# Regrouping squares, taps, one weight load and the delta steps in a hybrid decoder layer

### What is the reference?

```
h = rmsnorm(x);  u = h @ w_in   # conf_val | conf_gate | q k v | z | beta | a
conf = silu(layernorm(depthwise_conv31(conf_val * sigmoid(conf_gate))))
q, k, v = silu(depthwise_conv4(qkv));  q, k = l2norm(q), l2norm(k)
o = gated_delta_rule(q, k, v, g, beta, S0)     # chunked, sequential over chunks
o = rmsnorm_per_head(o) * silu(z)
x = x + concat(conf, o) @ w_out
gate, val = depthwise_conv3(rmsnorm(x) @ w_up)
x = x + (silu(gate) * val) @ w_down
x = x + (p @ w_ple) * sigmoid(x @ w_ple_gate)
y = rmsnorm(x)
```

### What does the change do?

Four things. The squares of the eight q and k channel groups are formed by VectorE right behind their convolution into four buffers instead of two, and TensorE sums them in two clusters of four. The 31 taps are issued in four pieces (8, 8, 8 and 7 taps), with a projection between two pieces, or other units in block 0. The first half of w_out leaves the ring of weights and is loaded into the space of q, k, v once the block's last delta state is done. The count that spaces the delta steps takes in only the up, convolution, down and norm columns, and the factor 1.38 is gone; the output sum of a prompt chunk no longer has a step of its own.

```diff
--- before.py
+++ after.py
@@ -52,7 +52,7 @@
         out += [("wi", b, g) for g in (range(6) if b else (2, 3, 4, 5, 0, 1))]
         if b:
             out += ffn_groups(b - 1)
-        out += [("wo", b, h) for h in range(2)]
+        out += [("wo", b, 1)]
     return out + ffn_groups(LASTB)
 
 
@@ -66,7 +66,7 @@
 
 def mix_cols(u):
 
-    return {"z": 32, "glu": 64, "cconv": 90, "ln": 48}.get(u[0], 4)
+    return {"z": 32, "glu": 64, "cconv": 30, "ln": 48}.get(u[0], 4)
 
 
 def passes(b):
@@ -79,7 +79,9 @@
     yield ("tail", b)
     for k in range(4 if b else 0):
         yield ("glu", b, k)
-    conv = {2 + 4 * p: [("cconv", b, p)] for p in range(passes(b))} if b else {}
+    conv = {g: [("cconv", b, 0, g)] for g in range(4)} if b else {}
+    if b and passes(b) > 1:
+        conv[6] = [("cconv", b, 1, g) for g in range(4)]
     for c in range(16 if b else 12):
         if c < 12:
             yield ("qkv", b, c)
@@ -87,10 +89,12 @@
             yield ("z", b, c - 12)
         if c in (4, 8, 12):
             yield ("qconv", b, c // 4 - 1)
+            for k in range(c - 4, c if c < 12 else 0):
+                yield ("sqv", b, k)
         for u in conv.get(c, ()):
             yield u
-        if 4 < c < 13:
-            yield ("sq", b, c - 5)
+        if c in (7, 11):
+            yield ("sq", b, c // 8)
         if c < 9:
             yield ("coef", b, c)
         if c == 12:
@@ -108,7 +112,6 @@
             yield ("gfin",)
     if b == 0:
         yield ("qconv", b, 2)
-        yield ("sq", b, 7)
         yield ("coef", b, 9)
         yield ("coef", b, 10)
     else:
@@ -121,7 +124,7 @@
 
     out = [("z", b, c) for c in range(4)] + [("glu", b, k) for k in range(4)] + [("histout", b)]
     for p in range(passes(b)):
-        out += [("cconv", b, p)]
+        out += [("cconv", b, p, g) for g in range(4)]
     out += [("ln", b, piece, 0) for piece in range(5)]
     return [(mix_cols(u), [u]) for u in out] + [(40, us) for us in norm_units(b + 1)]
 
@@ -152,8 +155,9 @@
                 yield [("stateso", b, t, h)]
         else:
             yield [("statev", b, t)]
-            yield [("stateo", b, t)]
-        yield [("osum", b, t)]
+            yield [("stateo", b, t), ("osum", b, t)]
+        if t >= npt:
+            yield [("osum", b, t)]
         if t == npt + ns - 1:
             yield [("osq", b, t)]
             yield [("orstd", b, t)]
@@ -255,7 +259,7 @@
             dense = ffn_units(b - 1, norm_units(b + 1) if b < LASTB else [])
         if b:
             steps.remove([("otail", b, nt - 1)])
-        total = sum(cols for cols, us in dense)
+        total = sum(cols for cols, us in dense if not us or us[0][0] not in ("xres", "pt", "normf", "ple", "finsq", "fin") and us[0][-1] != "ple")
         put, done, passed = 0, 0, 0
         whole = sum(3 if us[0][0] in ("statesv", "stateso") else 1 for us in steps)
         for n, us in enumerate(steps):
@@ -263,7 +267,7 @@
                 yield u
             behind = 0
             passed += 3 if us[0][0] in ("statesv", "stateso") else 1
-            while put < len(dense) and (done < total * passed / (whole * (1.38 if b else 1.0)) or n == len(steps) - 1):
+            while put < len(dense) and (done < total * passed / whole or n == len(steps) - 1):
                 for u in dense[put][1]:
                     yield u
                 done += dense[put][0]
@@ -449,13 +453,14 @@
     qkvT = sb("qkvT", [128, 12, 512], BF16)
     szT = sb("szT", [128, 4, 512], BF16)
     qkv_flat = qkvT[:].rearrange("p c n -> p (c n)")
+    wo0 = qkv_flat[:, 0:4096].rearrange("p (k n) -> p k n", n=512)
     hTa_flat = hTa[:].rearrange("p k n -> p (k n)"); mix_flat = mixT[:].rearrange("p k n -> p (k n)")
     cbs = hTf[:].rearrange("p k n -> p (k n)")[:, 0:2432].rearrange("p (k n) -> p k n", k=4)
     hTax = uniS[:, 0:1024].rearrange("p (k n) -> p k n", n=128)
     mixx = hTax
     qkvx = uniS[:, 1024:2560].rearrange("p (k n) -> p k n", n=128)
     szx = uniS[:, 2560:3072].rearrange("p (k n) -> p k n", n=128)
-    sqbx = [uniS[:, 3072 + i * 128:3200 + i * 128] for i in range(2)]
+    sqbx = [uniS[:, at:at + 128] for at in (3072, 3200, 4416, 4544)]
     pTx = uniS[:, 3328:3584].rearrange("p (k n) -> p k n", n=128)
     ptx = uniS[:, 3584:3840]
     x5 = hTa_flat[:, 0:2048].bitcast(F32)
@@ -483,7 +488,7 @@
     small = sb("small", [128, 70])
     ptile4 = sb("ptile4", [128, 4, 256], BF16); pT = sb("pT", [128, 2, 512], BF16)
     tmk = sb("tmk", [128, 4, 128], BF16)
-    sqb = [sb("sqb%d" % i, [128, 512], BF16) for i in range(2)]; ones_b = sb("ones_b", [128, 1], BF16)
+    sqb = [sb("sqb%d" % i, [128, 512], BF16) for i in range(4)]; ones_b = sb("ones_b", [128, 1], BF16)
     gU = sb("gU", [128, 4, 128]); ETm = sb("ETm", [128, 4, 128]); Em = sb("Em", [128, 4, 128])
     A_bf = sb("A_bf", [128, 4, 128], BF16); qkT = sb("qkT", [128, 4, 128], BF16)
     Pm = [sb("Pm%d" % i, [128, 4, 128], BF16) for i in range(2)]
@@ -707,25 +712,25 @@
                     ins = pe.matmul(o[:, 32 + t * 4:36 + t * 4], lhsT=Bsum[v][:], rhs=cf[:, 1, t * 4:(t + 1) * 4], start=True, stop=True)
                 ins.then_inc(*fills("gc", b))
             elif kind == "sq":
-                c = u[2]
-                if c == 0:
+                if u[2] == 0:
                     take("qn", b)
                     banks.held.add(banks.of[("qn", b)][0])
                     if b == 0:
                         pe.wait_ge(*done("c_oneb", 0))
-                pe.wait_ge(*done("sqb", b, c))
-                for t in range(nt):
-                    ins = pe.matmul(bank("qn", b)[:, t * 8 + c:t * 8 + c + 1], lhsT=sqb[c % 2][:, tcols(t)] if t < 4 else sqbx[c % 2], rhs=ones_b[:], start=True, stop=True)
-                if c < 7:
-                    ins.then_inc(*sig("sq_used", b, c))
+                for c in range(u[2] * 4, u[2] * 4 + 4):
+                    pe.wait_ge(*done("sqb", b, c))
+                    for t in range(nt):
+                        ins = pe.matmul(bank("qn", b)[:, t * 8 + c:t * 8 + c + 1], lhsT=sqb[c % 4][:, tcols(t)] if t < 4 else sqbx[c % 4], rhs=ones_b[:], start=True, stop=True)
+                if u[2] == 0:
+                    ins.then_inc(*sig("sq_used", b))
                 else:
                     ins.then_inc(*fills("qn", b))
             elif kind == "cconv":
-                p = u[2]
+                p, g = u[2], u[3]
                 r = 0 if ns else p
                 c0, c1 = rngs(b)[r]
                 n = min(c1, L) - c0
-                if p == 0:
+                if p == 0 and g == 0:
                     pe.wait_ge(*done("dgc", 0))
                     pe.wait_ge(*done("cbp_head", b))
                     for kk in range(4):
@@ -733,12 +738,12 @@
                             pe.wait_ge(*drained("gluv", b, kk, rr))
                     if ns:
                         pe.wait_ge(*done("cbs_in", 0))
-                if not (ns and p):
+                if g == 0 and not (ns and p):
                     for k in range(4):
                         take("cconv", b, k, r)
                     for k in range(4):
                         banks.held.add(banks.of[("cconv", b, k, r)][0])
-                for j in range(CK):
+                for j in range(g * 8, min(g * 8 + 8, CK)):
                     for turn in range(SIDE):
                         for i in range(SIDE):
                             kin = (i + turn) % SIDE
@@ -939,13 +944,16 @@
                     pe.wait_ge(*mixed(b))
                 pe.wait_ge(*drained("ot", b, t))
                 for h in range(2):
-                    if t == 0:
-                        weights(("wo", b, h))
+                    if t == 0 and h:
+                        weights(("wo", b, 1))
+                    elif t == 0:
+                        pe.wait_ge(*done("wo0", b))
                     o = take("wout", b, t, h)
+                    half = wbuf(("wo", b, 1)) if h else wo0
                     for kc in range(8):
-                        ins = pe.matmul(o, lhsT=mix(t * 128, t * 128 + 128)[:, kc, :], rhs=wbuf(("wo", b, h))[:, kc, :], start=kc == 0, stop=kc == 7)
+                        ins = pe.matmul(o, lhsT=mix(t * 128, t * 128 + 128)[:, kc, :], rhs=half[:, kc, :], start=kc == 0, stop=kc == 7)
                     ins.then_inc(*fills("wout", b, t, h))
-                    last_of(("wo", b, h), ("wout", b, t, h))
+                last_of(("wo", b, 1), ("wout", b, t, 1))
             elif kind == "up":
                 i, q = u[2], u[3]
                 if i == 0 and q == 0:
@@ -1091,6 +1099,8 @@
                 for c, r in itertools.product(range(u[2] * 4, u[2] * 4 + 4), range(len(rngs(b)))):
                     c0, c1 = rngs(b)[r]
                     act.wait_ge(*filled("qconv", b, c, r))
+                    if b:
+                        act.wait_ge(*filled("wout", b - 1, sum(BLOCKS[b - 1]) - 1, 1))
```

(21 more changed lines are left out.)

### What does the profiler show before the change?

One profiled execution on the slowest core, in us unless ns is written; L12 is line 12 of the kernel. 1 busy time (PEld: TensorE's weight loads), 2 busy tenths in 40 slices (PEclk: granted clock), 3 DMA queues, 4 the chain that ended last, 5 costly groups with the idle time before them and its releaser, 6 DMA issues.

```text
span 1626.8 us, 41099 instructions; the slowest of 8 cores (1610.4 to 1626.8 us)
## 1 busy us (share of the span) xinstructions
PE 1269.1 (78%) x14800; PEld 715.7 (44%) x14800; DVE 711.3 (44%) x1279; ACT 564.9 (35%) x1083; POOL 349.5 (21%) x859
## 2 busy tenths in 40 slices
PE   3685644886888898778988988757788798799896
PEld 2354434443544444434555445435444443355442
DVE  3344355413465546223656444023555435433215
ACT  2342332225334414145444142245444314223204
POOL 4311125102332221113232111003222201211100
PEclk9888767899999999989999989889999898899998
DMA  7741014733544486624555857113433368545361
GB/s 139 142 66 47 2 40 156 160 62 53 89 85 84 104 146 161 129 53 74 91 89 105 167 146 144 28 28 60 79 64 68 72 108 196 96 93 106 75 123 65
DMA packets 31201, 154.33 MB, mean 95 GB/s; under 512 B 3872, under 2 KB 8992, under 8 KB 17184
## 3 DMA queue, kind: packets, MB, share of 16 engines
q0 software_dynamic: 18720, 113.94, 40.5%
q1 hardware_dynamic: 12288, 37.77, 6.8%
HBM read 250.81 MB, written 15.55 MB: 164 GB/s over the span
## 4 chain that ended last, share of the span: by engine, by line
PE 64%; issue 14%; DVE 9%; ACT 7%; DMA 3%; POOL 1%; DVEq 1%; ACTq 0%; SPq 0%; POOLq 0%
PE pb L959 17%; PE pb L998 10%; PE pb L658 7%; PE pb L747 3%; PE pb L1024 2%; PE pb L946 2%; PE pb L981 2%; PE pb L643 2%; PE pb L647 2%; PE pb L830 2%; PE pb L777 1%; DMA wr<-w_in 1%; PE pb L760 1%; PE pb L849 1%; PE pb L632 1%
## 5 line engine op out<-in xcount | busy, mean ns | idle before, releaser
L959 PE MATMUL pb<-hTf,wr 128*128 128x512 bf16 x1408 | 341.9, 388 | 7.4 <-ACT sig L1246 3.1
L959 PEld LDWEIGHTS pb<-hTf,wr 128*128 128x128 bf16 x1408 | 132.2, 100 | 146.0 <-issue 23.4
L998 PE MATMUL pb<-wr,uniA 128*128 128x512 bf16 x704 | 163.1, 389 | 11.8 <-DVE uniA L1594 7.0
L658 PE MATMUL pb<-hTa,wr 128*128 128x512 bf16 x512 | 136.2, 416 | 11.3 <-issue 5.8
L998 PEld LDWEIGHTS pb<-wr,uniA 128*128 128x128 bf16 x704 | 68.8, 100 | 92.7 <-issue 18.9
L1194 ACT ACTIVATE PTm<-pb 128x512 bf16<-128x512 f32 x102 | 60.9, 597 | 131.4 <-PE pb L830 131.2
L1647 POOL DMA_DIRECT2D wr<-w_up x44 | 26.0, 590 | 343.1 <-PE pb L959 231.6
L1594 DVE SCALAR_TENSOR_TENSOR uniA<-pb,consts_sb,sig 128x512 bf16<-128x512 f32 x88 | 62.0, 746 | 56.7 <-ACT sig L1246 56.7
L1461 DVE CAST Pm<-pb 128x512 bf16<-128x512 f32 x85 | 58.3, 686 | 63.7 <-PE pb L835 63.6
L1466 DVE TENSOR_TENSOR Rm<-Rm,pb 128x512 bf16<-128x512 bf16 x102 | 69.3, 679 | 36.5 <-PE pb L849 36.3
L658 PEld LDWEIGHTS pb<-hTa,wr 128*128 128x128 bf16 x512 | 50.0, 104 | 72.8 <-issue 32.8
(11 more groups left out here) (343 smaller groups left out, 2325.0 us busy)
## 6 DMA issues: line engine op xcount, KB each, us to landing
wr<-w_up POOLq DMA_DIRECT2D x44, 1024.0 KB, 8.8
wr<-w_in POOLq DMA_DIRECT2D x24, 1024.0 KB, 10.6
wr<-w_down POOLq DMA_DIRECT2D x16, 1024.0 KB, 8.6
wr<-w_out POOLq DMA_DIRECT2D x8, 1024.0 KB, 10.1
wr<-w_pg POOLq DMA_DIRECT2D x8, 1024.0 KB, 9.5
y_p<-uniC SPq DMA_DIRECT2D x16, 512.0 KB, 2.7
uniC<-x_p SPq DMA_DIRECT2D x13, 512.0 KB, 7.4
uniA<-x_p SPq DMA_DIRECT2D x13, 512.0 KB, 14.5
```

The source lines that it names most:

```text
L658: ins = pe.matmul(o[:, 0:c1 - c0], lhsT=w[:, kc, (c % 4) * 128:(c % 4 + 1) * 128], rhs=hta(c0, c1)[:, kc, :], start=kc == 0, stop=kc == 7)
L959: ins = pe.matmul(o[:, 0:c1 - c0], lhsT=wbuf(("wu", b, i))[:, kc, q * 128:(q + 1) * 128], rhs=htf(c0, c1)[:, kc, :], start=kc == 0, stop=k ...
L998: ins = pe.matmul(bank("down", b, h, t), lhsT=act_rows(t * 128, t * 128 + 128)[:, k0 + kk, :], rhs=wbuf(("wd", b, h, g))[:, kk, :], start= ...
```

### What were the times without the change?

| | before |
|---|---|
| median of 3 runs | 1629.98 us (1628.82 to 1760.23) |
| the profiled execution, slowest core | 1627.81 us, span 1626.8 us |
| TensorE matmul busy | 1269.1 us, 78% |
| VectorE / ScalarE / GpSimd busy | 44% / 35% / 21% |
| chain that ended last | PE 64%, issue 14%, DVE 9%, ACT 7%, DMA 3% |
| projections of block 1 | 309 to 408 us of the span, TensorE busy 77.1 us |
| delta steps of block 0 | 135 to 291 us, TensorE busy 79.7 us, granted clock 0.72 |

### What was predicted before the run?

The prediction took TensorE's instruction stream, busy 78% of the span, as the bound. Its terms of 30, 20, 5, 9.5 and 10 us were summed to 75 us, about half counted: 40 us less, 1590 us, range 1564 to 1622.

### What happened to the run time?

The edit saved 5.4% of the run time.

The changed kernel takes 1541.82 us in the median of four runs (1540.5 to 1543.93), against 1629.98 us before. The ratio, with the kernel before run on the same chip, is 0.9459, 95% interval 0.9441 to 0.9478, which is 88 us. The profiled execution has a span of 1542.9 us on its slowest core, core 5, which was the slowest core before too.

What follows compares the result with a forecast made beforehand.

Steps and rivals of the forecast that it cites:

- The spacing: Delta steps spread to the last down product get more dense work behind each; of their largest wait, 39.2 us, 10 us go.
- The squares in two clusters: Sums of squares, three projections later: TensorE's waits of 31.5 and 7.8 us on VectorE nearly all go, 30 us.
- The taps in pieces: 31 taps wait 38.5 us on issue; a projection in between lets issue catch up, 20 us, plus 5 filling block-one delta waits.
- The w_in load: With half of w_out outside the weight ring, the next block's w_in arrives earlier: 9.5 us.
- The discount by half: About half of the 75 us counted, since removed waits come back at evictions, first taps, delta-output transposes and shared banks: 40 us.
- The way to the other side: Waits only shift to banks and evictions; late delta steps add 3 to 5 us at three seams, ending near 1635 us.

### Why was the prediction wrong?

The main cause of the measured outcome is the spacing of the delta steps: with the old spacing put back, and the load of the half of w_out kept clear of the down products, the kernel took 1588.02 us instead of 1541.82 us, by the ratios 40 of the 88 us. The direction was right, but the forecast of 1590 us with a range from 1564 to 1622 us missed. Two steps carry the miss of 48 us: the spacing was sized at 10 us and gave 40, and 35 us of the sum of 75 were taken off as waits that come back, which the kernel did not lose. A third step, the taps between projections, had its mechanism wrong. Point by point:

- The spacing, forecast at 10 us, measured 40 us (32 us, between 20 and 44, when it was put alone on the kernel before). The forecast read one row, the 39.2 us that TensorE waited for VectorE's copies of the delta levels, 23.3 us of it outside block 0. That part alone fell by 16.5 us, to 6.8. And the loss in the stretches with delta steps beside the up products was spread over many rows of a few us: TensorE stood idle 71.6 us in them before and 39.3 us after. In the up and down stretches together another 14.3 us came as less busy time for nearly the same matmuls; the granted clock of two of the three up stretches went from 0.96 and 0.95 to 0.99 and 1.00. A sum over the stretch would have shown this, one row did not.
- The squares in two clusters, forecast at 30 us before the discount, measured 24 us, give or take 11: with them summed one by one again the kernel took 1566.69 us. The wait of 39.3 us went, and waits for ScalarE's evictions (8.8 us) and for the decay's coefficients (7.6 us) stand in its place. So the step was near right.
- The taps in pieces, forecast at 20 us for issue between projections and 5 us for filling the first block, measured 16 us in all, give or take 11, and the other way round: 22 us in the first block up to its first w_out product, and nothing in the projections, which took 328.0 us with the pieces and 328.2 us with the taps whole, averaged over the cores. The total was near by luck, as the reason was false. The forecast said that issue catches up behind a projection. Idle time on issue in the projections did fall, by 7 us and not 20, but one wait of 3.52 us took the place of several short ones of 1.73 us and less, the clock fell behind it, and other waits and a longer busy time took the 7 us back. With the taps whole in blocks 1 to 3 alone the kernel took 1535.11 us, 7 us less than the changed one; half of that is a wait of 4.0 us of w_out for a gate product's eviction, which the pieces bring along.
- The w_in load, forecast at 9.5 us, measured 8.8 us on the slowest core (19.2 and 19.9 us from the first w_out product to the next block's first product, then 14.6 and 15.7 us) and 7 us averaged over the cores. The load itself is now waited for once, 3.1 us in block 0. No run put this load back alone.
- The discount by half, 75 us to 40, had no row behind it. The terms as measured, 40, 24, 16 and 9 us, add up to 89 us, and the kernel gained 88. With 8 to 11 us of uncertainty in each of the first three, an agreement to 1 us is chance, but it leaves no room for a discount of 35 us; by the averages over the cores they are 41, 20, 19 and 7 us against 86. Waits did come back, those named above, but they are inside the measured terms.
- The way to the other side, that the late delta steps cost 3 to 5 us at each of three seams, came true at one. The longest wait of a norm transpose in the down stretch of block 2 rose from 8.0 to 11.8 us, averaged over the cores, and was 8.0 us again with the old spacing and the late load; it is in the 40 us already. The last transposes of the delta output waited 0.25 us in block 1 and nothing in blocks 2 and 3.

### What carries over to other kernels?

When a latency chain runs beside dense work, give it all of the dense work that may carry it, and look at TensorE's idle time in the whole stretch (71.6 us, of which 32 went), not at the largest row of waits. A long run of small matmuls is worth cutting up where a chain waits for its turn (22 us in block 0), and not where the engine is busy anyway (nothing in the projections of blocks 1 to 3, and 7 us lost behind them). A load that is tied to an event moves when the event moves: with the old spacing, the same load in the same place of the code cost 14 to 18 us. And a stretch in which the work is the same differs by some us between cores, so stretches of two kernels are compared over all cores: the slowest cores alone showed a loss of 8 us in the projections (332.5 against 324.1 us) where the average over eight shows 0.7.

### What did the runs show of the hardware?

An idle wait can cost more than its length. Seam of block 1, kernel before:

```profile
655.32 3.57 PE L643 MATMUL pb<-hTa,wr 128*128 128x512 bf16 x8 [4.48 <-DMA wr<-w_in]
```

and kernel after:

```profile
604.13 1.89 PE L648 MATMUL pb<-hTa,wr 128*128 128x512 bf16 x8
```

The same eight matmuls took 3.57 us behind a wait of 4.48 us and 1.89 us without it. The granted clock was 0.50 in the first row and 1.00 in the second, the lower and the upper of the two levels, 1.2 and 2.4 GHz. Not every wait does this: at the same seam core 0 waited 2.52 us and then took 1.89 us, core 7 waited 2.89 us and then took 3.57 us. The Trainium skill, page "TensorE: Matmul & The Clock Gate", section "Wait — 56ns, not 53.3ns?", gives 426.7 ns from start to start for 512 columns at the lower clock and 215.7 ns at the full one; the starts of these rows agree (604.13 to 605.85 us for eight, 215 ns each, and 655.32 to 658.68 us, 420 ns each).

In the kernel before, runs of the 32x32 taps stall on issue after each 128 matmuls with their 128 weight loads, 1.73 us at a time in the projections of block 2, 256 instructions from stall to stall. The Trainium skill, page "Runtime: NRT & Kernel Launch", section "Instruction fetch mechanics", says that instruction memory is refilled in blocks of 256 instructions; the distance agrees. That the refill is what these stalls wait for is an inference from the distance; no run here tests it. The same section of the Trainium skill also calls the cost of crossing a block mostly hidden; if the inference holds, it is not hidden here, at 1.73 us against 2.0 us of work.
